# Modulation weights split into two float32r halves in pieces of 256 columns, the first gate weight fetched in that stage, and attention keys transposed in pairs

## The chip, the cores and the metric

The kernel runs on one core of a Trainium2 chip. A core has TensorE (PE, matrix products, with its weight loads shown as PEld), VectorE (DVE), ScalarE (ACT), GpSimd (POOL) and SyncE (SP), and 16 DMA engines. Each engine carries out its own list of instructions strictly in order and meets the others at semaphores. The metric is the device time of one execution in microseconds (us): lower is better. TensorE's granted clock is one of two levels, 1.2 or 2.4 GHz, and the profile shows it as a share of 2.4 (PEclk).

## The reference

One step of a decoder layer for 1024 prompt tokens and 8 sample tokens, width 1024. A conditioning vector gives six modulation vectors; the first two shift and scale the normalised input h, from which one wide projection gives all queries, keys, values and gate logits.

```python
mod = jnp.einsum('bd,de->be', jax.nn.silu(c), w['w_ada']) + w['b_ada']      # 9 rows x 6144
sh1, sc1, ga1, sh2, sc2, ga2 = jnp.split(mod[:, None, :], 6, axis=-1)
h = _rms(x, w['norm1_g']) * (1.0 + sc1) + sh1
z = h @ w['w_in']                                                          # 1944 + 2048 columns
...
ks = _rms(sk, knorm[1])                  # keys of the selected blocks, of the window, of the
kd = _rms(dk.reshape(...), w['diff_k_norm'])   # differential branch: each a normalised column range of z
...
x = x + ga1 * ((g_a * y_a + g_b * y_b) @ w['w_out'])
h2 = _rms(x, w['norm2_g']) * (1.0 + sc2) + sh2
x = x + ga2 * ((jax.nn.silu(u_gate) * u_val) @ w['w_ffn_out'])
```

All is float32. Where the kernel wants the precision of float32 at the rate of the one-pass type float32r, it splits an operand into a high part (its float32r copy) and a low part (the rest) and multiplies high and low apart.

## The kernel before, in words

The program is a row of stages, each a block in which every engine has its own instruction list; engines leave a block together.

1. `modulation_and_h`. SP loads w_ada in 12 pieces of 512 columns (2 MB each) into three buffers `wr`, then the 1944 first columns of w_in in 4 pieces. PE multiplies each piece in full float32 with the 9 transposed conditioning rows `cT` (line 213, 8 blocks of 128 rows), VectorE adds the bias into `mod` (L258), PE transposes the four 128-column parts (L205) and VectorE copies them to `modT` (L253). From piece 6 on, "units" are worked off between pieces, three per piece and 16 in all: PE transposes a 128x512 block of the normalised x (L228), ScalarE scales and shifts it into `hf` (L185), VectorE writes its high part `hT_hi` (L281) and its low part `hT_lo` (L283). ScalarE has nothing but the units, nine sums of squares (L174) and the issue of twenty small loads (`load_constants`, L1812 to L1820). At the end PE multiplies the 8 sample rows with the w_in pieces (L239) and VectorE copies the results to `zd` (L299).
2. `gates_and_decode`. POOL loads 16 gate weights of 128 columns, one after the other, into two buffers `raw` (L1994); VectorE splits each (L2315, L2317); PE multiplies (L2144), and the decode attention of the sample tokens is woven in.
3. `project_token_major`. PE multiplies h with the 1944 columns for the prompt; results go to `z`. POOL multiplies the differential queries with their gain (L378, L380).
4. `prepare_keys`. Six key ranges: VectorE multiplies a range with its inverse norm (`knorm`, L563), writes it twice side by side with the gain (`kdup`, L569), PE transposes eight 128x128 blocks (L538), ScalarE copies the high part of all 128 rows (L521), VectorE subtracts to get the low part in the lower 64 rows (L546). The compressed key `kc` goes through at the end.
5. `attention` and `tail` (output projection and feed-forward), which the change doesn't touch.

The order of the work in these stages is written out by hand in each engine's list; no scheduler moves anything.

Of the kernel before, what the change touches and what calls it, by code (L numbers as in the profile page):

```python
# [21 lines left out]
P = 128  # L22
# [29 lines left out]
MODC = 512  # L52
NMOD = 6 * D // MODC

# [43 lines left out]
def modulation_and_h(nc, io, g):  # L98


    ZC = 486
    NZ = ZW // ZC
    with Scope(nc, "mod") as s:

        wr = [s.sb(f"wr{i}", [P, KD, MODC]) for i in range(3)]
        c9 = s.sb("c9", [NC9, D])
        cT = s.sb("cT", [P, KD, NC9])
        mod = s.sb("mod", [NC9, 6 * D])
        x = s.sb("x", [P, TT, D])
        xs = s.sb("xs", [NDEC, D])  # L110
        junk = s.sb("junk", [P, D])
        ssq = s.sb("ssq", [P, TT + 1])
        rstd = s.sb("rstd", [P, TT + 1])
        gains = s.sb("gains", [16, P])
        hf = [s.sb(f"hf{i}", [P, 512]) for i in range(2)]
# [3 lines left out]
        pm = [s.ps(f"pm{i}", [NC9, MODC]) for i in range(3)]  # L119
        pt = [s.ps(f"pt{i}", [P, 512]) for i in range(3)]  # L120
        pq = s.ps("pq", [P, 4 * NC9])
        c_in, w_in, x_in, xs_in = s.sem("c_in"), [s.sem(f"w_in{i}") for i in range(3)], [s.pool_sem(f"x_in{t}") for t in range(TT)], s.pool_sem("xs_in")
        silu_done, cT_ps, cT_done = s.sem("silu"), s.sem("cT_ps"), s.sem("cT_done")
        mod_ps, mod_sb, modT_ps, modT_sb = (s.sem(n) for n in ("mod_ps", "mod_sb", "modT_ps", "modT_sb"))
        mod_out, z_sb = s.pool_sem("mod_out"), s.sem("z_sb")
        sq_done, std_done, rstd_done, xn_done = (s.sem(n) for n in ("sq", "std", "rstd", "xn"))
        coef, h_ps, h_sb, h_split, hs_ps, hs_st, g_ps = (s.sem(n) for n in ("coef", "h_ps", "h_sb", "h_split", "hs_ps", "hs_st", "g_ps"))
        ss0 = s.sem("ssq0")
        w_ada = io["w_ada"][0].rearrange("(k p) n -> p k n", p=P)
        w_z = io["w_in"][0].rearrange("(k p) n -> p k n", p=P)  # L130
        x_v = io["x_prompt"][0].rearrange("(t p) d -> p t d", p=P)

        FIRST = 6
        units = lambda n: range(max(0, 3 * (n - FIRST)), max(0, min(2 * KD, 3 * (n - FIRST) + 3)))
        with nc.Block() as block:

            @block.sync
            def _(sp):

                sp.dma_start(c9[0:NDEC, :], io["c_sample"]).then_inc(c_in, 16)  # L140
                sp.dma_start(c9[NDEC:NC9, :], io["c_prompt"]).then_inc(c_in, 16)
                sp.dma_start(mod[:], io["b_ada"].broadcast_to([NC9, 6 * D])).then_inc(c_in, 16)
                sp.dma_start(gains[0:8, :], io["norm1_g"][0].rearrange("(k p) -> k p", p=P)).then_inc(c_in, 16)
                sp.dma_start(gains[8:16, :], io["norm2_g"][0].rearrange("(k p) -> k p", p=P)).then_inc(c_in, 16)
                for n in range(NMOD + NZ):
                    if n >= 3:
                        sp.wait_ge(mod_ps, n - 2)
                    if n < NMOD:
                        sp.dma_start(wr[n % 3][:], w_ada[:, :, n * MODC:(n + 1) * MODC]).then_inc(w_in[n % 3], 16)
                    else:  # L150
                        c = (n - NMOD) * ZC
                        sp.dma_start(wr[n % 3][:, :, 0:ZC], w_z[:, :, c:c + ZC]).then_inc(w_in[n % 3], 16)

            @block.gpsimd
            def _(pool):

                pool.dma_start(xs[:], io["x_sample"].rearrange("b t d -> (b t) d")).then_inc(xs_in, 16)
                for t in range(TT):
                    pool.dma_start(x[:, t, :], x_v[:, t, :]).then_inc(x_in[t], 16)
                pool.wait_ge(mod_sb, NMOD)  # L160
                pool.dma_start(io["mod_d"][:], mod[:]).then_inc(mod_out, 16)
                pool.wait_ge(mod_out, 16)

            @block.scalar
            def _(act):
                act.wait_ge(c_in, 80)
                act.activation(c9[:], c9[:], ACT.Silu).then_inc(silu_done, 1)
                act.wait_ge(ss0, 1)
                act.wait_ge(xs_in, 16)
                act.activation(junk[0:NDEC, :], xs[:], ACT.Square, accum_out=ssq[0:NDEC, TT:TT + 1]).then_inc(sq_done, 1)  # L170
                for t in range(TT):
                    act.wait_ge(x_in[t], 16)
                    act.wait_ge(sq_done, t + 1)
                    act.activation(junk[:], x[:, t, :], ACT.Square, accum_out=ssq[:, t:t + 1]).then_inc(sq_done, 1)  # L174
                load_constants(act, io, g)
                act.wait_ge(rstd_done, 1)
                act.activation(rstd[:], rstd[:], ACT.Sqrt).then_inc(std_done, 1)

                for n in range(2 * KD):
                    k = n // 2  # L180
                    act.wait_ge(h_ps, n + 1)
                    act.wait_ge(coef, 1)
                    if n >= 2:
                        act.wait_ge(h_split, n - 1)
                    act.activation(hf[n % 2][:], pt[n % 3][:], ACT.Identity, bias=g.modT[:, k, NDEC:NC9],  # L185
                                   scale=aT[:, k, NDEC:NC9]).then_inc(h_sb, 1)

            @block.tensor
            def _(pe):
# [5 lines left out]
                pe.transpose(pt[0][:, 0:16], gains[:], g.ident[0:16, 0:16]).then_inc(g_ps, 1)  # L195
                pe.wait_ge(cT_done, 2)

                def mod_transposed(n):

                    pe.wait_ge(mod_sb, n + 1)  # L200
                    if n:
                        pe.wait_ge(modT_sb, n)
                    for q in range(4):
                        at = n * MODC + q * P
                        mm = pe.transpose(pq[:, q * NC9:(q + 1) * NC9], mod[:, at:at + P], g.ident[0:NC9, 0:NC9])  # L205
                    mm.then_inc(modT_ps, 1)

                for n in range(NMOD):
                    pe.wait_ge(w_in[n % 3], n // 3 * 16 + 16)
                    if n >= 3:  # L210
                        pe.wait_ge(mod_sb, n - 2)
                    for k in range(KD):
                        mm = pe.matmul(pm[n % 3][:], cT[:, k, :], wr[n % 3][:, k, :], start=(k == 0), stop=(k == KD - 1))
                    mm.then_inc(mod_ps, 1)
                    if n:
                        mod_transposed(n - 1)
                    if n == FIRST:
                        pe.wait_ge(xn_done, TT + 1)
                        for k in range(KD):
                            mm = pe.transpose(pc[:, k, 0:NDEC], xs[:, k * P:(k + 1) * P], g.ident[0:NDEC, 0:NDEC])  # L220
                        mm.then_inc(hs_ps, 1)

                    for u in units(n):
                        k, half = u // 2, u % 2
# [4 lines left out]
                        mm.then_inc(h_ps, 1)  # L229
                mod_transposed(NMOD - 1)  # L230
                pe.wait_ge(coef, 3)
                for n in range(NMOD, NMOD + NZ):
                    pe.wait_ge(w_in[n % 3], n // 3 * 16 + 16)
# [2468 lines left out]
```

## Time and profile before

| | us |
|---|---|
| time, median of 3 runs (lowest to highest) | 2142.87 (2142.08 to 2144.78) |
| the profiled execution's own time | 2140.83 |
| its span | 2139.0 |
| PE busy over the span | 2000.1 |
| DVE, ACT, POOL busy over the span | 1119.0, 634.9, 115.5 |
| mean granted TensorE clock | 0.969 |

The span is the stretch that the trace covers, and the profiled time lies 1.8 us above it. Busy time of an engine is summed over its instructions. For PE it is modelled from pipelined instructions: two that follow each other overlap, so that their spacing and not their own duration tells how long a row of them takes. The part of the program that the change touches is the first 148 us and the stretch from 680 to 710 us.

### The profile page before, as it was taken

What the parts mean: (1) busy time and instruction counts of PE and PEld (TensorE: products, weight loads), DVE (VectorE), ACT (ScalarE), POOL (GpSimd) and SP (SyncE); (2) the same over time, 40 slices, a digit from 0 to 9 for tenths busy, and PEclk for the clock granted to TensorE, in tenths of its full rate; (3) what the DMA queues carried; (4) which work ended last, traced back from release to release, by engine and by line L of the source; (5) the groups of instructions that cost most, each with busy time, mean ns of one, the idle gap of its engine ahead of it and who ended that gap; (6) DMA issues with size and microseconds to landing.
All of it is one profiled execution on the core that took longest, in us unless ns stands there. A gap on an engine that the chain in (4) does not pass through costs nothing. (4 is left out here: it accounts for less than half of the span.)

```text
span 2139.0 us, 34068 instructions
## 1 busy us (share of the span) xinstructions
PE 2000.1 (94%) x12752; PEld 1826.2 (85%) x12752; DVE 1119.0 (52%) x2497; ACT 634.9 (30%) x1249; POOL 115.5 (5%) x176
## 2 busy tenths in 40 slices
PE   5979999998997699999998999999999999999997
PEld 1328798787997588888888999899999999999997
DVE  0425233332252677777775545655555555655555
ACT  2113243331222466666564133311010111101011
POOL 1012010101300100000200000000000000000000
PEclk9989999999998799999899999999999999999999
DMA  9756463521101000000002540211011110111102
GB/s 326 255 185 201 140 180 96 158 88 38 51 26 64 0 2 1 1 1 1 1 1 70 177 148 21 86 34 59 29 59 41 47 59 29 59 29 59 39 0 80
DMA packets 134204, 157.46 MB, mean 74 GB/s; under 512 B 15619, under 2 KB 102499, under 8 KB 134036
## 3 DMA queue, kind: packets, MB, share of 16 engines
q1 hardware_dynamic: 120622, 129.97, 19.2%
q0 software_dynamic: 4832, 17.15, 2.6%
q10 hardware_dynamic: 8640, 8.89, 1.2%
q8 instruction: 68, 1.11, 0.2%
q14 instruction: 42, 0.34, 0.1%
HBM read 139.53 MB, written 18.54 MB: 74 GB/s over the span
## 5 line engine op out<-in xcount | busy, mean ns | idle before, releaser
L1761 DVE SCALAR_TENSOR_TENSOR l_x2T<-tail_bank,g_modT,l_x2T 128x344 f32<-128x344 f32 (+1 forms) x528 | 265.4, 566 | 102.0 <-PE tail_bank L1506 101.8
L1506 PE MATMUL tail_bank<-l_wo 128*128 128x344 f32 x1584 | 270.2, 319 | 2.8 <-DVE late_total_s L1767 2.8
L1506 PEld LDWEIGHTS tail_bank<-l_wo 128*128 128x128 f32 x1584 | 252.7, 188 | 3.3 <-issue 3.3
L1370 ACT ACTIVATE l_act<-tail_bank 128x344 f32<-128x344 f32 x66 | 30.2, 458 | 525.4 <-PE tail_bank L1488 525.4
L801 PE MATMUL nsa_out<-zs_z,nsa_probT 128*128 128x64 f32 (+1 forms) x1344 | 176.6, 277 | 5.8 <-DVE zs_z L957 5.6
L801 PEld LDWEIGHTS nsa_out<-zs_z,nsa_probT 128*128 128x128 f32 x1344 | 169.7, 199 | 7.6 <-DVE zs_z L957 7.5
L1488 PE MATMUL tail_bank<-late_words_hi,l_uhi 128*128 128x344 f32 x528 | 169.6, 321 | 4.0 <-DVE l_act L1745 4.0
L1488 PE MATMUL tail_bank<-late_words_lo,l_uhi 128*128 128x344 f32 x528 | 169.2, 321 | 0.0
L1488 PE MATMUL tail_bank<-late_words_hi,l_ulo 128*128 128x344 f32 x528 | 169.2, 320 | 0.0
L1488 PE MATMUL tail_bank<-late_words_lo,late_wo 128*128 128x344 f32 x528 | 169.1, 320 | 0.0
L1488 PE MATMUL tail_bank<-late_words_hi,l_wo 128*128 128x344 f32 x528 | 169.1, 320 | 0.0
L1488 PE MATMUL tail_bank<-late_words_hi,late_wo 128*128 128x344 f32 x528 | 168.8, 320 | 0.0
L897 ACT ACTIVATE nsa_prob<-nsa_prob,nsa_nmax 128x256 f32<-128x256 f32 (+7 forms) x192 | 142.8, 745 | 57.7 <-DVE nsa_nmax L1017 56.6
L1745 DVE TENSOR_TENSOR l_act<-tail_bank,l_act 128x344 f32<-128x344 f32 x66 | 34.1, 517 | 210.0 <-PE tail_bank L1488 208.8
L2144 PE MATMUL dec_gacc<-h_hT_hi,dec_whi 128*128 128x344 f32 x384 | 133.3, 347 | 11.0 <-DVE dec_wlo L2317 11.0
L2144 PE MATMUL dec_gacc<-h_hT_lo,dec_whi 128*128 128x344 f32 x384 | 125.4, 326 | 0.0
L2144 PE MATMUL dec_gacc<-h_hT_hi,dec_wlo 128*128 128x344 f32 x384 | 125.0, 326 | 0.0
L783 PE MATMUL nsa_tp<-g_ident,nsa_prob 128*128 128x128 f32 x672 | 109.3, 289 | 12.6 <-ACT nsa_probT L883 7.4
L883 ACT ACTIVATE nsa_probT<-nsa_tp 128x512 f32<-128x512 f32 (+3 forms) x160 | 82.2, 514 | 95.9 <-PE nsa_tp L783 95.1
L1488 PEld LDWEIGHTS tail_bank<-late_words_hi,l_uhi 128*128 128x128 f32 x528 | 99.8, 189 | 4.3 <-issue 4.2
L783 PEld LDWEIGHTS nsa_tp<-g_ident,nsa_prob 128*128 128x128 f32 x672 | 81.4, 147 | 23.9 <-ACT nsa_prob L897 8.0
L1488 PEld LDWEIGHTS tail_bank<-late_words_lo,l_uhi 128*128 128x128 f32 x528 | 99.8, 189 | 0.0
(470 smaller groups left out, 4135.7 us busy)
## 6 DMA issues: line engine op xcount, KB each, us to landing
mod_wr<-in_w_ada SPq DMA_DIRECT2D x12, 2048.0 KB, 8.9
kin_kin<-in_cache_kv SPq DMA_DIRECT2D x64, 256.0 KB, 3.5
late_gate<-in_w_ffn_in SPq DMA_DIRECT2D x22, 512.0 KB, 5.8
l_raw_o<-in_w_ffn_out SPq DMA_DIRECT2D x22, 512.0 KB, 3.6
late_raw<-in_w_ffn_in SPq DMA_DIRECT2D x22, 512.0 KB, 5.6
gate_d<-dec_gate ACTq DMA_DIRECT2D x48, 172.0 KB, 2.5
late_gate<-gate_d SPq DMA_DIRECT2D x8, 1032.0 KB, 5.3
dec_raw<-in_w_in POOLq DMA_DIRECT2D x16, 512.0 KB, 6.2
```

Source lines behind the costliest of these rows:

```text
L783: mm = pe.transpose(tp[gr][:, (q - 4 * gr) * P:(q - 4 * gr + 1) * P], probabilities(t)[:, q * P:(q + 1) * P], g.ident[:])
L801: mm = pe.matmul(out[jb.group % 2][:, jb.b, 0:w], probT[t % 2][:, q, :], g.z[:, jb.k0 // P + q, at:at + w], start=(q == 0), stop=(q == til ...
L883: act.activation(probT[t % 2][:, 0:n, :].rearrange("p a b -> p (a b)"), tp[0][:, 0:n * P], ACT.Copy).then_inc(tp_act, 1)
L897: act.activation(pr, pr, ACT.Exp, bias=negmax, scale=-1.0, accum_out=sums).then_inc(p_full, 1)
L1370: act.activation(sg[(j + c) % 2], pg[(j + c) % 2][:, 0:TCH], ACT.Silu).then_inc(silu_done, 1)
L1488: mm = pe.matmul(banks[b][:, 0:TCH], w[j][:, v * KD + k, :], h[:, k, tok(c)], start=(k == 0 and q == 0), stop=(k == KD - 1 and q == 2))
L1506: mm = pe.matmul(po[u % 4][:, 0:TCH], w[j][:, k * P:(k + 1) * P], a[j][:, tok(c)], start=(q == 0), stop=(q == 2))
L1745: dve.tensor_tensor(av[b], pv[b][:, 0:TCH], sg[b], ALU.mult).then_inc(a_done, 1)
L1761: mm = dve.scalar_tensor_tensor(out=here, in0=po[u % 4][:, 0:part_w(c)], scalar=g.modT[:, 5 * KD + k, NDEC:NC9], in1=here, op0=ALU.mult, o ...
L2144: mm = pe.matmul(gacc[G % 2][:, 0:TCH], x[n % 2][:, k, :], b[:, k, tok], start=(k == 0 and q == 0), stop=(k == KD - 1 and q == 2))
```

## The change

Modulation. A piece is now 256 columns (24 pieces of 1 MB, five buffers), and the w_in part is 8 pieces of 243 columns. ScalarE copies each piece to its high part `whi` (2048 elements a partition), VectorE subtracts 6 of 8 row blocks for the low part `wlo` and POOL the other two. `whi` and `wlo` have two buffers each. The conditioning's high and low part stand side by side in `c18` (18 columns), so that PE needs two float32r products per row block, 16 per piece. The 18 result rows are copied to `mod`, and a product with `pick` (two unit matrices on each other) adds the two halves while it transposes; the bias is added after that. The units come one per piece, from piece 11 on. Their low part moves from VectorE to POOL. The load of the constants stands after piece 9 on ScalarE. `mod` is no longer written to memory. SP fetches the first gate weight (`graw0`) at the end of the stage. Keys. Two ranges are handled side by side, which makes 3 rounds of transposes for 6; each half of the rows gives the high part of one key and the low part is written to the other half. The gain of the differential keys is multiplied into that of the queries.

```diff
+    WC = 256
+    NMOD = 6 * D // WC
+    ZC = ZW // 8
+    RAWS = 5
+    POOL_K = 6
+    RATE, UNIT0 = 8, 11
+        unit_at = lambda m: m - UNIT0 if 0 <= m - UNIT0 < 2 * KD else None
# SyncE
+                    if m >= RAWS:
+                        old = m - RAWS
+                        if old < NMOD:
+                            sp.wait_ge(lo_dve, old + 1)
+                            sp.wait_ge(lo_pool, old + 1)
+                        else:
+                            sp.wait_ge(z_ps, old - NMOD + 1)
...
+                sp.dma_start(g.graw0[:], w_all[:, :, C_M:C_M + P]).then_inc(g.graw_in, 16)
# GpSimd
+                for m in range(NMOD):
+                    pool.wait_ge(w_hi, m + 1)
+                    pool.tensor_tensor(wlo[m % 2][:, POOL_K:KD, :], wr[m % RAWS][:, POOL_K:KD, :], f32(whi[m % 2][:, POOL_K:KD, :]),
+                                       ALU.subtract).then_inc(lo_pool, 1)
+                    low_h(unit_at(m))
# ScalarE
+                def shifted(u):
+                    if u is not None:
+                        k = k_of(u)
+                        act.wait_ge(h_ps, u + 1)
...
+                        act.activation(hf[:, u % 3, :], pt[u % 3][:], ACT.Identity, bias=g.modT[:, k, NDEC:NC9],
+                                       scale=aT[:, k, NDEC:NC9]).then_inc(h_sb, 1)
...
+                for m in range(NMOD):
+                    loaded(act, m)
+                    if m >= 2:
+                        act.wait_ge(mod_ps, m - 1)
+                    act.activation(whi[m % 2][:], wr[m % RAWS][:], ACT.Copy).then_inc(w_hi, 1)
+                    if 1 <= m <= TT + 1:
...
+                        square(m - 1)
+                    if m == TT + 1:
+                        act.wait_ge(rstd_done, 1)
+                        act.activation(rstd[:], rstd[:], ACT.Sqrt).then_inc(std_done, 1)
+                        load_constants(act, io, g)
+                    shifted(unit_at(m))
# TensorE
+                for m in range(NMOD):
+                    pe.wait_ge(lo_dve, m + 1)
+                    pe.wait_ge(lo_pool, m + 1)
...
+                    for k in range(KD):
+                        for q, b in enumerate((whi, wlo)):
+                            mm = pe.matmul(pm[m % 3][:], c18[:, k, :], b[m % 2][:, k, :], start=(k == 0 and q == 0), stop=(k == KD - 1 and q == 1))
+                    mm.then_inc(mod_ps, 1)
+                    if m:
+                        mod_transposed(m - 1)
...
+                    turned(unit_at(m))
# VectorE
+                for m in range(NMOD):
+                    dve.wait_ge(w_hi, m + 1)
+                    dve.tensor_tensor(wlo[m % 2][:, 0:POOL_K, :], wr[m % RAWS][:, 0:POOL_K, :], f32(whi[m % 2][:, 0:POOL_K, :]),
+                                      ALU.subtract).then_inc(lo_dve, 1)
+                    if m >= 1:
+                        mod_copied(m - 1)
+                    if m >= 2:
+                        mod_biased(m - 2)
...
+                    high_h(unit_at(m))
# gates_and_decode
-                load_weights(0)
+                    if n == 0:
+                        dve.wait_ge(g.graw_in, 16)
# prepare_keys, TensorE and the low part
+                for i in range(3):
...
+                        mm = pe.transpose(pk[i % 2][:, t * P:(t + 1) * P], kn[i % 2][:, t].rearrange("p a b -> p (a b)"), g.ident[:])
+                own, other = upper[i % 2], upper[1 - i % 2]
+                dve.tensor_tensor(g.kk[i][other, :], pk[i // 2 % 2][own, :], f32(g.kk[i][own, :]), ALU.subtract).then_inc(klo, 1)
```

ScalarE's list before, from the end of the constants: behind them stand the root for the norms and then nothing but the sixteen units (L185, `hf`).

```order
L1818 DMA c_pe<-in_nsa_cmp_pe 32x64
L1819 DMA c_wcol<-in_nsa_cmp_wk 32x1
L1820 DMA c_wcol<-in_nsa_cmp_wv 32x1
L177 ACT_TABLE_LOAD
L177 ACTIVATE mod_rstd<-mod_rstd 128x9
L185 ACTIVATE mod_hf<-mod_pt,g_modT,mod_aT 128x512 x16
```

ScalarE's list now, from the end of the constants: the copies (L224, `whi`) of pieces 10 and 11, unit 0 (L214), the copy of piece 12, unit 1, and so on.

```order
L1908 DMA c_wcol<-in_nsa_cmp_wk 32x1
L1909 DMA c_wcol<-in_nsa_cmp_wv 32x1
L224 ACTIVATE mod_whi0<-mod_wr0 128x2048
L224 ACTIVATE mod_whi1<-mod_wr1 128x2048
L214 ACTIVATE mod_hf<-mod_pt0,g_modT,mod_aT 128x512
L224 ACTIVATE mod_whi0<-mod_wr2 128x2048
L214 ACTIVATE mod_hf<-mod_pt1,g_modT,mod_aT 128x512
L224 ACTIVATE mod_whi1<-mod_wr3 128x2048
L214 ACTIVATE mod_hf<-mod_pt2,g_modT,mod_aT 128x512
```

What moved: the units stood alone, and now the copy of every piece from 12 on stands behind the unit of the piece before it. The copies are new.

TensorE's list before, around the first units: a piece's products (L213), its transposes (L205), and three units of four transposes each (L228).

```order
L213 MATMUL mod_pm<-mod_wr,mod_cT 9x512 x8
L205 MATMUL mod_pq<-g_ident,mod_mod 128x9 x4
L228 MATMUL mod_pt<-g_ident,mod_x 128x128 x12
L213 MATMUL mod_pm<-mod_wr,mod_cT 9x512 x8
L205 MATMUL mod_pq<-g_ident,mod_mod 128x9 x4
```

TensorE's list now, at unit 0: the end of the products of piece 11 (L276), the products with `pick` (L256), the unit (L266), and the first products of piece 12.

```order
L276 MATMUL mod_pm2<-mod_whi0,mod_c18 18x256
L276 MATMUL mod_pm2<-mod_wlo0,mod_c18 18x256
L256 MATMUL mod_pq<-mod_pick,mod_mod1 128x9 x2
L266 MATMUL mod_pt0<-g_ident,mod_x 128x128 x4
L276 MATMUL mod_pm0<-mod_whi1,mod_c18 18x256
L276 MATMUL mod_pm0<-mod_wlo1,mod_c18 18x256
```

A unit still stands behind the products of its piece, but these now wait for both low parts, which are made from ScalarE's copy.

## Rows read from the trace of the kernel before

**Rows 1.** Windows of the first stage: busy us (count) per engine, PEclk, DMA share, GB/s.
```profile
20.00:30.00 10.00, 6.24 (x12) 1.21 (x13) 0.00 (x0) 3.45 (x6) 0.00 (x0) 1.00 1.04 387
...
90.00:100.00 10.00, 10.00 (x36) 3.26 (x35) 4.00 (x9) 2.23 (x3) 0.00 (x0) 1.00 0.74 261
```

**Rows 2.** Waits from 0 to 150 us; then those of SP's queue.
```profile
DVE mod_mod L258 <- PE mod_pm L213: 71.0, 11, 21.2
...
PE mod_pm L213 <- DMA mod_wr<-in_w_ada: 12.8, 1, 12.8
...
SPq L149 <- PE mod_pm L213: 70.6, 9, 12.2
```

**Rows 3.** Timeline of the first stage: start us, us, engine, line, operation.
```profile
22.67 1.06 ACT L174 ACTIVATE mod_junk<-mod_x 128x1024 f32<-128x1024 f32 x1 [0.81 <-DMA mod_x<-in_x_prompt]
...
24.73 0.40 ACTq L1812 DMA_DIRECT2D c_gain<-in_nsa_q_norm  x1
...
35.16 1.28 ACT L177 ACT_TABLE_LOAD   x1 [9.29 <-issue]
...
68.65 7.04 PE L213 MATMUL mod_pm<-mod_wr,mod_cT 128*9 128x512 f32 x16
...
120.33 0.66 PE L228 MATMUL mod_pt<-g_ident,mod_x 128*128 128x128 f32 x4
...
121.02 0.78 ACT L185 ACTIVATE mod_hf<-mod_pt,g_modT,mod_aT 128x512 f32<-128x512 f32 x1 [5.91 <-PE mod_pt L228]
...
121.33 26.25 PE L239 MATMUL mod_pm<-mod_wr,mod_hs 128*8 128x486 f32 x64
...
121.83 0.43 DVE L281 CAST h_hT_hi<-mod_hf 128x512 fp32r<-128x512 f32 x1 [0.96 <-ACT mod_hf L185]
...
147.61 0.65 DVE L299 COPY dz_zd<-mod_pm 8x486 f32<-8x486 f32 x1 [5.87 <-PE mod_pm L239]
```

**Rows 4.** Timeline of the next stage's start: ScalarE, VectorE, two neighbouring products of TensorE.
```profile
148.57 1.82 ACT L2069 ACTIVATE dec_sq<-dz_zd 8x1944 f32<-8x1944 f32 x1 [26.78 <-PEq L135]
...
156.59 0.69 DVE L2315 CAST dec_whi<-dec_raw 128x1024 fp32r<-128x1024 f32 x1 [8.32 <-DMA dec_raw<-in_w_in]
...
159.62 0.49 PE L2144 MATMUL dec_gacc<-h_hT_hi,dec_whi 128*128 128x344 f32 x1
...
159.91 0.49 PE L2144 MATMUL dec_gacc<-h_hT_hi,dec_wlo 128*128 128x344 f32 x1
```

**Rows 5.** Chain of waits late in the program: start us, us, what.
```profile
2093.61 3.79 PE tail_bank L1488 x24
```

**Rows 6.** Windows where TensorE works in bursts, in the key stage and behind it.
```profile
688.00:710.00 22.00, 11.25 (x49) 8.89 (x49) 18.01 (x22) 6.15 (x6) 0.00 (x0) 0.58 0.00 0
...
712.00:722.00 10.00, 8.10 (x34) 7.20 (x35) 4.15 (x11) 2.97 (x5) 3.52 (x7) 0.50 0.00 0
```

**Rows 7.** Timeline: subtractions and products of two operands on VectorE and POOL.
```profile
592.23 2.86 DVE L423 TENSOR_TENSOR h_zlo<-h_zraw,h_zhi 128x2592 fp32r<-128x2592 f32 x1
...
569.41 1.05 POOL L378 TENSOR_TENSOR zs_z<-zs_z,at_rs 128x512 f32<-128x512 f32 x1 [52.73 <-DVE at_rs L441]
```

**Rows 8.** Timeline where POOL and VectorE meet; then VectorE's line over the whole trace.
```profile
1031.20 3.21 POOL L747 TENSOR_TENSOR zs_z<-zs_z,c_subln 128x1024 f32<-128x1024 f32 x1
...
1032.46 2.10 DVE L1052 TENSOR_SCALAR at_tcmp<-at_tcmp 128x256 f32<-128x256 f32 x1
...
L1052 DVE TENSOR_SCALAR at_tcmp<-at_tcmp x8: 281/283/2102, 715.5 to 1092.7; 128x256 f32<-128x256 f32 x8
```

**Rows 9.** Timeline of the key stage on VectorE.
```profile
698.96 0.69 DVE L563 TENSOR_TENSOR keys_knorm<-zs_z,at_rs 128x512 f32<-128x512 f32 x1
...
702.20 0.69 DVE L563 TENSOR_TENSOR keys_knorm<-zs_z,at_rs 128x512 f32<-128x512 f32 x1
...
708.53 0.15 DVE L575 RECIPROCAL keys_kcs<-keys_kcs 32x1 f32<-32x1 f32 x1
...
709.90 0.19 DVE L584 TENSOR_TENSOR at_kkc<-keys_pkc,at_kkc 64x32 fp32r<-64x32 f32 x1
```

More of the change, by code:

```diff
@@ L188, in _ @@
+                for m in range(NMOD, NMOD + NZ):
+                    shifted(unit_at(m))
             @block.tensor
@@ L194, in _, with mod_transposed, turned @@
                 mm.then_inc(cT_ps, 1)
-                pe.transpose(pt[0][:, 0:16], gains[:], g.ident[0:16, 0:16]).then_inc(g_ps, 1)
+                pe.wait_ge(rows_in, 48)
+                pe.transpose(pt[0][:, 0:64], rows64[:], g.ident[0:64, 0:64]).then_inc(r_ps, 1)
                 pe.wait_ge(cT_done, 2)
[L198 to L205, printed above, removed]
-                    mm.then_inc(modT_ps, 1)
[L208 to L224, printed above, removed]
+                pe.wait_ge(picked, 1)
+                pe.wait_ge(r_done, 2)
+                def mod_transposed(m):
+                    pe.wait_ge(mod_sb, m + 1)
+                    if m:
+                        pe.wait_ge(modT_sb, m)
+                    for q in range(2):
+                        mm = pe.matmul(pq[:, q, :], mod[m % 2][:, q * P:(q + 1) * P], pick[:], start=True, stop=True)
+                    mm.then_inc(modT_ps, 1)
+                def turned(u):
+                    if u is not None:
+                        half, k = half_of(u), k_of(u)
+                        pe.wait_ge(xn_done, 1 + 4 * (half + 1))
                         if u >= 3:
@@ L579, in _ @@
                 dve.tensor_tensor(kcd[:], kc[:].unsqueeze(1).broadcast_to([32, 2, HD]),
[L580 to L581 removed]
+                                  g.gain[0:32, 1:2, :].broadcast_to([32, 2, HD]), ALU.mult).then_inc(kcd_done, 1)
+                for i in range(2):
+                    low(dve, i)
+                dve.wait_ge(kc_ps, 1)
                 dve.tensor_copy(g.kkc[:], pkc[:]).then_inc(cs, 1)
@@ L584, in _ @@
                 dve.tensor_tensor(g.kkc[HD:P, :], pkc[HD:P, :], f32(g.kkc[HD:P, :]), ALU.subtract).then_inc(cs, 1)
+                for i in range(2, 6):
+                    low(dve, i)
 def key_chunks(n):
@@ L1836, in gates_and_decode @@
     with Scope(nc, "dec") as s:
-        raw = [s.sb(f"raw{i}", [P, KD, P]) for i in range(2)]
+        raw = [g.graw0, s.sb("raw1", [P, KD, P])]
         whi = [s.sb(f"whi{i}", [P, KD, P], F32R) for i in range(2)]
```

299 lines of the change are left out of this document (162 added, 137 removed).

## The prediction

> **What bounds the kernel now.** I read the windows first: through the first stage TensorE is busy in every window once the weights are there, at the fast clock, while VectorE, ScalarE and the DMA engines have room (0.74 of a DMA engine's time at 90 us) [rows 1]. The waits say the same from the other side: VectorE and SP's loads wait for TensorE's products, and TensorE waits only once, 12.8 us for its first weights [rows 2]. The timeline gives the pace: the 8 row blocks of a 512-column piece, two passes each, take 7.04 us [rows 3]. The stage's last copy starts at 147.61 us [rows 3]; then the next stage waits 8.32 us for its first weight [rows 4]. These two, and the key stage, are what the change touches. Everything else I take as unchanged, because TensorE fills it.
>
> **The change, part by part.** I follow the new lists through the first stage with durations from rows, and compare the end with 147.6 us.
>
> *Prices.* ScalarE's copy has 2048 elements a partition; 1944 took 1.82 us [rows 4], so 1.9 us. VectorE's subtraction has 6x256 = 1536 elements; 2592 took 2.86 us [rows 7], so 1.75 us with the fixed part kept. POOL's has 512: two operands of that size took 1.05 us [rows 7], and I take 1.1. Both are set free by the same copy. Do they run beside each other? They don't [rows 8]: POOL's product beginning at 1031.20 us ended at 1034.41, and a VectorE instruction that begins inside it took 2.10 us where its median is 0.283 and ended within 0.2 us of it. So I add them: 2.85 us, with 1.75 as the lower bound. The Trainium skill, "GPSIMD Engine Reference", section "Key points", says that GpSimd shares its SBUF interfaces with VectorE and contends with VectorE instructions that have two SBUF inputs, which these subtractions are; it gives no amount. Without contention each period below would be 1.1 us shorter; with the row's it is as I have it.
>
> TensorE now has 16 one-pass products of 256 columns. At the fast clock 24 products of 344 columns take 3.79 us [rows 5], 158 ns each, so 256 columns cost some 120 ns and a piece 1.9 us. At the slow clock two neighbours of 344 columns start 0.29 us apart [rows 4], so 213 ns for 256 and a piece 3.4 us. Before, half a 512-column piece cost 3.5 us of TensorE. The unit's four transposes took 0.69 us until ScalarE could start (120.33 to 121.02), ScalarE 0.78, VectorE's high part 0.43 [rows 3]. At the slow clock I take 1.1 us for the transposes. The two small products with `pick` I put at 0.25, and each hand-over between engines at 0.05 to 0.2.
>
> *Pieces 0 to 9.* x and weights share the DMA engines, which move 387 GB/s [rows 1]. x (4.2 MB) comes in larger rows and gets most of it, so the first 1 MB piece lands at about 17.5 us (before, the first 2 MB kept TensorE waiting for 12.8 us [rows 2]). From then on a piece takes 2.7 us to load. The work takes longer: with two buffers for the halves, piece m's copy waits for the products of piece m-2, so two pieces take at least copy, subtractions, products and hand-overs: 1.9+2.85+1.9+0.4 = 7.1 us fast, 8.6 slow, or 3.6 to 4.3 us a piece. ScalarE's own load, copy and sum of squares (1.06 us and its read [rows 3]), is 3.1 and hides. The copy of piece 2 can start near 26, that of piece 9 near 53.
>
> *Constants.* ScalarE issues the twenty loads between 24.73 and 35.16 us: 10.4 us [rows 3]. Before, ScalarE then waited for norms anyway. Now they stand behind the root after piece 9 and ahead of the copy of piece 10, on which VectorE, POOL and TensorE wait. Nothing hides them but what TensorE still has of piece 9. Root at 59, copy 10 from 69. The copy of piece 11, its subtractions, unit 0 and the sample rows' transposes then bring the end of the copy of piece 12 to 86 us (77 to 88).
>
> *Pieces 12 to 23.* This is the step on which the result hangs. The copy of piece m+1 stands behind unit u(m) on ScalarE; the unit waits for its transposes, which on TensorE stand behind the products of piece m; these wait for both subtractions of piece m, which wait for the copy of piece m. All in one ring, nothing overlaps, five weight buffers don't help. A period is copy 1.9, subtractions 2.85, products 1.9 or 3.4, `pick` 0.2, transposes 0.7 or 1.1, unit 0.8, hand-overs 0.35: 8.7 us at the fast clock, 10.6 at the slow one. Which clock? TensorE would be busy 2.8 of 8.7 us or 4.7 of 10.6. In the key stage it was busy 11.25 of 22 us in such bursts, at a granted clock of 0.58; in the window behind, 8.10 of 10 at 0.50 [rows 6]. So mostly slow: I take 10.2. The Trainium skill, "TensorE: Matmul & The Clock Gate", Part 1, says that the throttled state is the default and activity releases it; by that alone each burst starts slow and a period is 10.6, 4 us more in all, and [rows 6] agree with it. From the copy of piece 12 to that of 23 there are 11 periods, 112 us (96 to 117). Another 9.5 us (8 to 10) bring the last products, unit 12 and the last `mod` rows: the w_in products start at 86+112+9.5 = 207.5.
>
> *w_in.* Same columns in smaller pieces: 26.3 us as before [rows 3], plus three units of 0.7 and 2 us until the clock is fast. They take the raw weights, loaded ahead, and nothing of ScalarE. The stage's last copy starts at 238 us: 90.4 us later than before.
>
> *First gate weight.* It is requested before the last five w_in pieces are multiplied and there in time. VectorE's 8.32 us wait [rows 4] goes, and VectorE and TensorE start some 7.7 us sooner (156.59 against the 148.9 at which VectorE enters the stage). What is late next are the norms of the new queries, which move up by about 6.5. A shorter pause may keep TensorE at the fast clock, worth up to 2. I take 8 (6 to 10). The second weight, now POOL's first issue, has the time of the first one before and is needed only when TensorE is through the first one.
>
> *Keys.* Rounds were 3.24 us apart on VectorE (698.96 to 702.20) [rows 9]. Three of six go: 9.7 us. The compressed key's tail (708.53 to 710.09, 1.6 us) moves under the pairs. The low parts are still six, and ScalarE's copies too, but the writes twice over are gone. I take 12 (8 to 14). The one product that folds the gain into the queries is 64 columns wide and beside TensorE's work, and no copy of `mod` to memory costs nothing: its wait was hidden behind TensorE's w_in products.
>
> *Sum.* 90.4 - 8 - 12 = +70.4 us. The profiled execution took 2140.83 us, so 2211.2. The median of the runs is 2.0 above it: **2213 us**.
>
> **Rivals.** *TensorE stays at the fast clock* in the ring. For it: it had the fast clock in this stage before [rows 1]. Against: it never paused there, and the bursts of [rows 6]. Period 8.7 and 3 us less at start and end of the ring: 82+96+8+28.5 = 214.5, +67-20 = +47, 2190 us. *VectorE and POOL do overlap*: the row that shows them apart is of another pair of instructions. Period 9.3 slow and less in the first pieces: about 80+102+9.5+30.5 = 222, +74-20, 2197; with the fast clock too, 2172. *Faster than before*: the units find their transposes ready and the ring doesn't close, so that the two-buffer pace of 3.6 us holds to the end. 26+22x3.6+10.4 = 115.6, six for the last piece, 28 for w_in: 150, +2.4-20, or 2125 us. It decides at a period of 3.8 us, where the stage ends at 168 and the 20 us of the other parts pay for it. For it: all loads of the single engines are under 3.8. Against: the written order, in which the transposes can't be ready. Transfers aren't a rival: 37 MB at 387 GB/s are 97 us.
>
> **How the numbers follow.** Forecast (ring, mostly slow clock, POOL and VectorE one after the other) 0.56, own range 2200 to 2230; fast clock 0.21; overlap 0.17; faster 0.05; and 0.01 that parts cancel. The low end 2177 leaves out the faster case and part of the overlap with a fast clock; the high end is a period of 10.7, a stage end at 247, gains of 13: +86, 2229, and I go to 2231 for hand-overs at their upper end. Within 0.2% (4 us) is about what a measurement can't tell from no change; slower by more 0.94, same 0.01, faster 0.05.
>
> **What would show it.** In the new profile: copies of pieces 12 to 23 about 10 us apart, each behind a unit; ScalarE, VectorE, POOL and TensorE each idle over half of that time; a clock near 0.5 to 0.6 from 70 to 205 us; POOL's and VectorE's subtractions not side by side; 10 us of ScalarE without work behind piece 9; SP waiting for low parts with all buffers full; the key stage some 12 us shorter and the wait for the first gate weight gone. The forecast is wrong if the copies follow each other at under 8.7 us, or if a unit's transposes come ahead of its piece's products. If the period is right and the total isn't, the first pieces or the clock are mis-sized.

## The result and the profile after

| | before | after |
|---|---|---|
| median of 4 runs each, us (lowest to highest) | 2142.47 (2139.24 to 2144.78) | 2220.31 (2217.97 to 2221.99) |
| the profiled execution's own time, us | 2140.83 | 2221.99 |
| its span, us | 2139.0 | 2219.8 |
| mean granted TensorE clock | 0.969 | 0.943 |

The changed kernel is slower: ratio 1.0364, 95% interval 1.0346 to 1.0382, or 78 us. 2213 us was forecast, from 2177 to 2231, with 0.94 on slower. The windows of the first stage, columns as in [rows 1], show what became of a full TensorE:

```profile
90.00:100.00 10.00, 4.46 (x24) 3.09 (x24) 5.74 (x9) 2.57 (x2) 3.97 (x3) 0.67 0.31 105
120.00:140.00 20.00, 9.12 (x48) 6.28 (x48) 4.81 (x9) 5.15 (x4) 7.84 (x5) 0.67 0.33 106
220.00:240.00 20.00, 20.00 (x101) 8.90 (x100) 3.12 (x8) 1.55 (x2) 2.53 (x2) 1.00 0.45 133
```

From 120 to 140 us PE is busy 9.12 of 20 us where it was 10.00 of 10 in [rows 1], DVE 4.81, ACT 5.15, POOL 7.84, the DMA engines 0.33. Nothing is near its limit, and the clock is 0.67 where it was 1.00. Every engine idles over half of the time, so they seem to wait for each other in turn. The waits of the first 250 us say in which order (us in total, times, longest):

```profile
ACT mod_hf L214 <- PE mod_pt L266: 116.1, 16, 10.9
POOL h_hT_lo L186 <- DVE h_hT_hi L332: 95.6, 16, 9.4
DVE h_hT_hi L332 <- ACT mod_hf L214: 79.0, 16, 6.3
PE mod_pm L276 <- issue: 78.6, 15, 12.8
```

ScalarE waits for the units' transposes 116.1 us in all. TensorE's own wait is listed as "issue", which means that this view names no releaser for it; the timeline below does: its first product starts at 132.25, 0.1 us behind the end of POOL's subtraction (129.31 + 2.83). SP's queue, which waited for TensorE's products in [rows 2], waits for the low parts, with all five buffers full:

```profile
SPq L156 <- POOL mod_wlo L190: 163.8, 23, 14.9
```

One turn of the ring, in the timeline of the changed kernel, from the copy of one piece to the next:

```profile
127.33 1.90 ACT L224 ACTIVATE mod_whi<-mod_wr 128x2048 fp32r<-128x2048 f32 x1
...
127.97 1.28 POOL L186 TENSOR_TENSOR h_hT_lo<-mod_hf,h_hT_hi 128x512 fp32r<-128x512 f32 x1 [5.99 <-DVE h_hT_hi L332]
129.26 1.76 DVE L347 TENSOR_TENSOR mod_wlo<-mod_wr,mod_whi 128x1536 fp32r<-128x1536 f32 x1 [1.37 <-ACT mod_whi L224]
129.31 2.83 POOL L190 TENSOR_TENSOR mod_wlo<-mod_wr,mod_whi 128x512 fp32r<-128x512 f32 x1
...
132.25 0.37 PE L276 MATMUL mod_pm<-mod_whi,mod_c 128*18 128x256 f32 x1 [5.63 <-issue]
...
135.62 0.61 PE L256 MATMUL mod_pq<-mod_pick,mod_mod 18*128 18x9 f32 x4
136.16 0.66 PE L266 MATMUL mod_pt<-g_ident,mod_x 128*128 128x128 f32 x4
136.86 0.78 ACT L214 ACTIVATE mod_hf<-mod_pt,g_modT,mod_aT 128x512 f32<-128x512 f32 x1 [7.63 <-PE mod_pt L266]
137.54 1.90 ACT L224 ACTIVATE mod_whi<-mod_wr 128x2048 fp32r<-128x2048 f32 x1
```

Read from start to start, the turn is copy 1.93, both subtractions 2.99, 16 products 3.37, `pick` 0.54, four transposes 0.70, unit 0.68: 10.21 us. Each waits for the one before; the small copies and h's halves lie beside it. TensorE's products start 0.21 us apart, which is its slow clock, but the four transposes behind them take 0.66 us, as they did at the fast clock in [rows 3].

The ends of the stretches that the sum was made of are in these lines of the same timeline (the copy of piece 9 and the root; unit 0 and the copy of piece 12; the last `pick` products and the w_in products; the stage's last copy, [rows 3] before):

```profile
55.94 1.91 ACT L224 ACTIVATE mod_whi<-mod_wr 128x2048 fp32r<-128x2048 f32 x1 [1.53 <-PE mod_pm L276]
...
61.48 0.21 ACT L231 ACTIVATE mod_rstd<-mod_rstd 128x9 f32<-128x9 f32 x1 [1.29 <-DVE mod_rstd L358]
...
85.96 0.78 ACT L214 ACTIVATE mod_hf<-mod_pt,g_modT,mod_aT 128x512 f32<-128x512 f32 x1 [10.92 <-PE mod_pt L266]
86.64 1.90 ACT L224 ACTIVATE mod_whi<-mod_wr 128x2048 fp32r<-128x2048 f32 x1
...
210.28 0.78 PE L256 MATMUL mod_pq<-mod_pick,mod_mod 18*128 18x9 f32 x4 [1.82 <-DVE g_modT L322]
...
211.00 4.87 PE L296 MATMUL mod_pm<-mod_wr,mod_hs 128*8 128x243 f32 x16
...
240.91 0.40 DVE L374 COPY dz_zd<-mod_pm 8x243 f32<-8x243 f32 x1 [2.88 <-PE mod_pm L296]
```

The copy of piece 23 starts at 198.93 us, eleven turns behind 86.64. The stage's last copy is 93.3 us later than in [rows 3]. Something else shows in the waits of the same 250 us, at the very start:

```profile
PE mod_pt L245 <- DMA mod_rows<-in_b_ada: 15.8, 1, 15.8
DVE g_gT L310 <- PE mod_pt L245: 15.6, 1, 15.6
```

The rows of the bias stand in the queue behind the first two weight pieces. TensorE transposes them before its first product, and VectorE waits for that ahead of its first subtraction. So the copy of piece 0 ends at 14.9 us, but its subtraction on VectorE starts only at 22.60 and its products at 24.66.

The first gate weight follows, where VectorE waited 8.32 us [rows 4], the keys' last pair, and the first transposes of the queries behind the key stage:

```profile
241.63 0.69 DVE L2406 CAST dec_whi<-dz_graw 128x1024 fp32r<-128x1024 f32 x1 [0.32 <-PEq L144]
...
243.65 0.42 PE L2232 MATMUL dec_gacc<-h_hT_hi,dec_whi 128*128 128x344 f32 x1 [2.77 <-DVE dec_wlo L2408]
...
780.43 4.98 DVE L627 TENSOR_TENSOR at_kkd<-keys_pk,at_kkd 64x1024 fp32r<-64x1024 f32 x4
...
787.99 1.97 PE L924 MATMUL nsa_sc<-g_ident,nsa_qd 128*128 128x128 f32 x8 [6.15 <-POOL nsa_qd L820]
```

The first gate product was at 158.60 us and is at 243.65: 85.0 later, so 8.3 of the 93.3 are won there. The key stage's first instruction on VectorE was at 680.00 and is at 768.09, 88.1 later; the queries' transposes were at 712.24 and are at 787.99, 75.8 later: 12.3 us won. At the end of the span the difference is 80.8.

### The profile page after: what moved, and what is told of

It reads as the page before. It is cut to its first block and busy times, and to the rows that moved or that the text cites. A ratio compares the mean times of both kernels' runs of the same rounds, so it can differ in the third digit from the quotient of the medians.

```text
span 2219.8 us, 34859 instructions
## 1 busy us (share of the span) xinstructions
PE 2005.5 (90%) x13032; PEld 1877.6 (85%) x13032; DVE 1153.5 (52%) x2531; ACT 678.3 (31%) x1273; POOL 197.3 (9%) x214
## 5 line engine op out<-in xcount | busy, mean ns | idle before, releaser
L276 PE MATMUL mod_pm<-mod_whi,mod_c 128*18 128x256 f32 x192 | 71.1, 379 | 89.0 <-issue 78.6
L276 PEld LDWEIGHTS mod_pm<-mod_whi,mod_c 128*18 128x18 f32 x192 | 25.6, 133 | 101.4 <-issue 85.8
```

Source lines behind the costliest of these rows:

```text
L276: mm = pe.matmul(pm[m % 3][:], c18[:, k, :], b[m % 2][:, k, :], start=(k == 0 and q == 0), stop=(k == KD - 1 and q == 1))
```

## The experiments

Each ratio is to the kernel before, timed in the same session, with its 95% interval. Differences in us are between medians, unless the text says that they are read from a trace.

**The ring, opened: units one piece later.** ScalarE, VectorE and POOL work off the unit of the piece before, so its transposes are ready.

```diff
-                    shifted(unit_at(m))
+                    shifted(unit_at(m - 1))
# and the same for high_h on VectorE and low_h on GpSimd, behind the last piece too
```

> The changed kernel with one edit: ScalarE, VectorE and POOL take unit u one piece later than TensorE transposes it, so that the copy of the next piece no longer stands behind transposes that wait for its predecessor. Ring theory: the 12 ring periods of 10.2 us fall to the load of the engines. VectorE's and POOL's two-operand work one after the other (1.76 + 1.07 + 1.27) and VectorE's casts and copies (0.43 + 0.55) make 5.1 us, TensorE at the slow clock 4.8. So about 5 us a period, 60 us less: 2160 us (2145 to 2175). Rival, that the stage is slow because each piece costs too much on one engine or in transfers: the period stays over 9 us and the time within 5 us of 2220. Rival, that the clock and not the order sets it: period near 8.7, 2202.

Measured: 2154.31 us (2150.06 to 2160.74), ratio 1.0065 (1.0043 to 1.0087). 66 of the 78 us are gone by the order of three short instructions, which lies in the range of the ring theory (2145 to 2175) and away from both rivals. The stage's last copy starts at 171.44 instead of 240.91. In the timeline the copies now come two by two:

```profile
109.31 1.91 ACT L224 ACTIVATE mod_whi<-mod_wr 128x2048 fp32r<-128x2048 f32 x1
...
111.25 1.76 DVE L347 TENSOR_TENSOR mod_wlo<-mod_wr,mod_whi 128x1536 fp32r<-128x1536 f32 x1 [1.37 <-ACT mod_whi L224]
111.29 2.84 POOL L190 TENSOR_TENSOR mod_wlo<-mod_wr,mod_whi 128x512 fp32r<-128x512 f32 x1
...
112.31 1.90 ACT L224 ACTIVATE mod_whi<-mod_wr 128x2048 fp32r<-128x2048 f32 x1
...
113.34 1.08 DVE L332 CAST h_hT_hi<-mod_hf 128x512 fp32r<-128x512 f32 x1
114.34 1.75 DVE L347 TENSOR_TENSOR mod_wlo<-mod_wr,mod_whi 128x1536 fp32r<-128x1536 f32 x1
114.50 2.72 POOL L186 TENSOR_TENSOR h_hT_lo<-mod_hf,h_hT_hi 128x512 fp32r<-128x512 f32 x1 [0.37 <-DVE h_hT_hi L332]
117.18 1.26 POOL L190 TENSOR_TENSOR mod_wlo<-mod_wr,mod_whi 128x512 fp32r<-128x512 f32 x1
...
119.60 1.90 ACT L224 ACTIVATE mod_whi<-mod_wr 128x2048 fp32r<-128x2048 f32 x1
```

Two pieces take 10.3 us where one took 10.2; over pieces 12 to 23 it is 5.17 us a piece (76.06 to 132.88), 5.1 expected. POOL's subtraction of 512 elements is 1.26 us when VectorE is idle (117.18) and 2.84 when it starts with VectorE's of 1.76 (111.29); VectorE's copy of 0.43 takes 1.08 when it starts inside POOL's (113.34).

**Constants first.** The twenty loads stand ahead of the first copy on ScalarE.

```diff
                 act.activation(c9[:], c9[:], ACT.Silu).then_inc(silu_done, 1)
+                load_constants(act, io, g)
...
-                        load_constants(act, io, g)
```

> The changed kernel with the load of the constants right behind the first activation on ScalarE, where it waits for its first weight piece anyway, in place of behind the root after piece 9. Stall theory: the 9.6 us that ScalarE waited there go and nothing takes their place, since five weight pieces lie ready by then: 2210 us (2207 to 2213). Rival: the twenty small transfers now collide with x and the first pieces, the first copy of a piece comes 2.4 us or more later and the gain is given back: 2217 or more.

Measured: 2215.72 us (2215.35 to 2218.88), ratio 1.0346 (1.0329 to 1.0363). That lies between what the theory and the rival gave. Piece 10 is copied at 63.33 instead of 71.33 and the stage ends 8.8 us sooner (232.10), but the first copies start 2 to 3 us later (15.08 for 13.00, 24.40 for 21.26), as the rival said, and of the 8.8 us some 4.6 are left in the median. So moving the constants is worth 8.8 us inside the stage and about half of it in the whole program; where the other half goes was not looked for.

**Low parts of the weights on VectorE alone.** POOL keeps the low parts of h.

```diff
-    POOL_K = 6
+    POOL_K = 8
# GpSimd's subtraction of the weights and the waits for lo_pool are gone
```

> The changed kernel with VectorE making the whole low part of a piece (2048 elements) and POOL none. If VectorE and POOL can't work on two operands at one time, VectorE alone (about 2.3 us) is shorter than the two one after the other (2.83 us): 0.5 us less in each ring period and half of it in the first pieces, some 8 us: 2212 us (2208 to 2216). If they do work side by side and POOL is only slow by itself, VectorE's 2.3 us still ends before POOL's 2.83 did, and the time is the same, but POOL's other subtraction (512 elements, 1.27 us with VectorE idle) shows what it needs alone. The rival that overlapping was worth 0.5 us a piece gives 2227.

Measured: 2213.57 us (2209.31 to 2214.71), ratio 1.0333 (1.0316 to 1.0350). The total is as expected, its place is not. VectorE alone needs

```profile
103.24 2.29 DVE L342 TENSOR_TENSOR mod_wlo<-mod_wr,mod_whi 128x2048 fp32r<-128x2048 f32 x1 [1.37 <-ACT mod_whi L220]
```

2.29 us for all 2048 elements, where the two engines together needed 2.99. But the copies of pieces 12 and 23 start at 81.40 and 193.10, still 10.15 us a turn; most of the 0.6 us that each turn should have lost shows on TensorE, from its first product to the unit: 5.0 us in this turn (105.59 to 110.62), 4.6 in the one above, at a clock of 0.61 from 80 to 200 us where it was 0.67. In three of the eleven turns the transposes were slow too (1.11 us for 0.66), and these took 10.6 us. What was won, 5.2 us, was won ahead of the ring (81.40 for 86.64). That giving a quarter of the work to a second engine costs time is shown for the subtraction itself (2.99 us for 2.29) and for the whole kernel (6.7 us).

**The keys alone,** in the kernel before.

```diff
+                for i in range(3):
...
+                own, other = upper[i % 2], upper[1 - i % 2]
+                dve.tensor_tensor(g.kk[i][other, :], pk[i // 2 % 2][own, :], f32(g.kk[i][own, :]), ALU.subtract).then_inc(klo, 1)
# and the readers of the keys; modulation and gates as before
```

> The kernel before with the pairs of keys alone (the key stage and the folded gain of the changed kernel). Key theory: the key stage is 12.3 us shorter, as it was in the changed kernel's trace (from the first product of the compressed keys to the first transposes of queries 32.2 us before, 19.9 after), of which a slower clock behind it gives back 0 to 4: 2130 to 2134 us. Rival, that the attention stage behind it waits for something else and takes it all back: 2139 or more.

Measured: 2128.61 us (2126.69 to 2131.66), ratio 0.9936 (0.9920 to 0.9953): 14.3 us faster, a little below the 2130 to 2134 that were expected. In the trace the key stage, from VectorE's first instruction to the queries' first transposes, takes 19.6 us (682.20 to 701.82) where it took 32.2 (680.00 to 712.24): 12.6 us less.

**The first gate weight alone,** in the kernel before.

```diff
+                sp.dma_start(g.graw0[:], w_z[:, :, C_M:C_M + P]).then_inc(g.graw_in, 16)
...
-                load_weights(0)
```

> The kernel before with one part of the change alone: the first gate weight is fetched at the end of the first stage, and VectorE no longer waits 8.3 us for it. In the changed kernel TensorE's first gate product came 8.3 us earlier against the stage's end, but only 5.3 us of it were left where the gate stage ends. If the rest goes the same way here: 2137.5 us (2135 to 2139). Rival, the 3 us were lost only because the changed kernel enters the stage with another clock and state of the queries: 2134.5 us.

Measured: 2133.76 us (2128.66 to 2138.57, 10 runs), beside 2141.73 for the kernel before; ratio 0.9968 (0.9951 to 0.9985). 8.0 us less by the medians, 6.9 by the ratio. That is nearer to the rival's number, though the interval (3 to 10 us) does not exclude 5.3, and the trace speaks for 5.3: the first gate product starts at 151.30 instead of 158.60, 7.3 us sooner, but the key stage only 5.1 us sooner (674.86 for 680.00). Between the two this run does not decide.

**Keys and gate weight, modulation as before.**

```diff
# both edits above in one kernel
```

> The kernel before with two parts of the change: keys in pairs and the first gate weight fetched early; the modulation as it was. If the parts are independent, the keys' 14.3 us and the gate's 5.3 add: 2123 us (2121 to 2126). Rival: the key stage's gain holds what the gate part would also give, since TensorE's clock falls in both pauses, and the sum is 2127 us or more.

Measured: 2122.90 us (2118.26 to 2124.61), ratio 0.9914 (0.9881 to 0.9947). This version is faster than both kernels, by 19 and 97 us. In the trace the parts add: the query transposes are at 694.15 us, 7.7 before those of the keys alone. The interval of the whole (11 to 25 us) is too wide to say so of the times, and it does not exclude the rival's 2127.

**All three mends in one,** with the whole change.

```diff
# shifted, high_h and low_h of unit_at(m - 1); load_constants first; POOL_K = 8
```

> All of the change, with the three edits of the runs before in one: units one piece later (alone 2154.3 us), constants first (alone 4.6 us), low parts of the weights on VectorE alone. With the ring open, theory one says that VectorE and POOL, one after the other, set the pace: 2.3 + 0.43 + 1.27 us and hand-overs, 4.3 us a piece where it was 5.15, 10 us over 12 pieces, so 2154.3 - 4.6 - 10 = 2140 us (2136 to 2145). Rival, the two buffers of the halves set it (copy, subtraction, products of 3.4 us at the slow clock, two pieces per turn): then VectorE's saving is worth half as much and less, and the time is 2146 us or more.

Measured: 2135.82 us (2131.21 to 2139.51, 10 runs), ratio 0.9972 (0.9957 to 0.9987). The total is just below what theory one gave, but its pace was not met: the copies of pieces 12 to 23 are 4.9 us apart (67.52 to 121.17), mostly still two by two, as the rival has it. More than expected was won ahead of them (67.52 for 76.06 with the units late alone). The stage's last copy starts at 160.63, still 13.0 us after [rows 3], and the time is 12.9 us above the version with the old modulation. So the pieces of 256 columns, mended, still lose 13 us.

**Three buffers for the halves** instead of two, in the version with all three mends.

```diff
-    RAWS = 5
+    RAWS = 3
+    HB = 3
-                    if m >= 2:
-                        act.wait_ge(mod_ps, m - 1)
-                    act.activation(whi[m % 2][:], ...
+                    if m >= HB:
+                        act.wait_ge(mod_ps, m - HB + 1)
+                    act.activation(whi[m % HB][:], ...
```

> As the run before it, and three buffers instead of two for the high and low halves (three for the raw weights instead of five, the same memory). If two buffers set the pace of pieces 0 to 9 (4.3 us a piece measured, where ScalarE's load is 3.1 and VectorE's 2.3), these go down to some 3.3 us a piece and the time is 10 us below the run before, about 2131 us; from piece 10 on VectorE and POOL would set the pace and nothing changes. Rival: the early pieces are held by the DMA transfers or by the single hand-overs: no change, within 3 us of the run before.

Measured: 2139.00 us (2136.72 to 2139.76, 10 runs), ratio 0.9989 (0.9977 to 1.0001). That is 3.2 us above the run before, so nothing was won, as the rival said. ScalarE's waits for TensorE ahead of its copies became waits for transfers, and the pieces came no sooner:

```profile
28.46 1.92 ACT L222 ACTIVATE mod_whi<-mod_wr 128x2048 fp32r<-128x2048 f32 x1 [0.83 <-DMA mod_wr<-in_w_ada]
...
34.31 1.91 ACT L222 ACTIVATE mod_whi<-mod_wr 128x2048 fp32r<-128x2048 f32 x1 [2.90 <-DMA mod_wr<-in_w_ada]
```

Three raw buffers are part of this edit, so it does not say what eight buffers of each kind would give.

**The ring opened on TensorE's side.** The transposes of a unit come ahead of its piece's products, and the units stay where the change had them; constants first and low parts on VectorE alone, as before.

```diff
                 for m in range(NMOD):
+                    if m > UNIT0:
+                        turned(unit_at(m))
                     pe.wait_ge(lo_dve, m + 1)
```

> The changed kernel with constants first and low parts on VectorE alone as in the run that took 2135.8 us, but the ring is opened in another way: from piece 12 on TensorE makes a unit's transposes ahead of its piece's products, and the units stay where they were on the other engines. Theory one: in the run before, ScalarE waited 43 us for transposes that stood behind slow products, so the two-piece turn held 1.1 us of transposes more than it need; the turn is now copy 1.9, subtraction 2.3, products up to 3.4, hand-overs 0.4, or 4.0 us a piece, and VectorE with POOL behind it allows 4.3 where 4.7 was measured: 5 us less, 2131 us (2127 to 2134). Rival: TensorE at the slow clock carries 4.8 us a piece (products 3.4, the two small ones 0.3, transposes 1.1) in whatever order: 2136 us, within 3.

Measured: 2135.81 us (2134.97 to 2147.63, 10 runs), ratio 0.9992 (0.9977 to 1.0007). The time is the rival's, its reason is not: TensorE had the fast clock (1.00 from 84 to 125 us), and the pace is the 4.3 us of theory one, 84.94 to 123.50 for nine pieces:

```profile
102.20 1.91 ACT L221 ACTIVATE mod_whi<-mod_wr 128x2048 fp32r<-128x2048 f32 x1
...
102.87 0.41 DVE L329 CAST h_hT_hi<-mod_hf 128x512 fp32r<-128x512 f32 x1
...
103.35 1.29 POOL L185 TENSOR_TENSOR h_hT_lo<-mod_hf,h_hT_hi 128x512 fp32r<-128x512 f32 x1 [2.97 <-DVE h_hT_hi L329]
...
104.14 2.65 DVE L344 TENSOR_TENSOR mod_wlo<-mod_wr,mod_whi 128x2048 fp32r<-128x2048 f32 x1 [0.87 <-ACT mod_whi L221]
...
106.44 1.91 ACT L221 ACTIVATE mod_whi<-mod_wr 128x2048 fp32r<-128x2048 f32 x1
```

VectorE's subtraction is listed from 104.14 but takes 2.65 us instead of 2.29: it gets going near the end of POOL's, 104.64. From there one engine or the other is at work all the time (2.15, then 0.83 with the small copies, then 1.29): 4.27 us, the pace. What it won there it had lost at the start, where the copy of piece 12 came at 75.04 instead of 67.52, behind unit 0 and its transposes.

**The same with a third buffer for the high half.**

```diff
-    RAWS = 5
+    RAWS = 4
# whi[m % 3], and the copy waits for mod_ps >= m - 2
```

> As the run before it, and three buffers for the high half (two for the low, four raw ones). Theory one: VectorE and POOL, one after the other, set the pace then, and a third buffer gives nothing: within 3 us of the run before. Rival: the two-piece turn of the high half still set it; then the pace goes from 4.3 towards 4.0 us and the time is 4 us or more below.

Measured: 2135.58 us (2129.30 to 2141.95, 10 runs), ratio 0.9979 (0.9960 to 0.9997). There is no change of the median, and the pace is again 4.27 us (92.00 to 117.64 for six pieces). VectorE with POOL sets it, not the buffers. Ahead of the ring the third buffer did help: the copy of piece 12 is at 69.15 for 75.04, and the stage's last copy at 154.21 for 160.09. But the execution that was profiled is also the fastest of the ten, so this is not shown for the others.

**Filling TensorE's pauses.**

```diff
+                    if m >= 3:
+                        pe.wait_ge(mod_sb, m - 2)
+                    if m > UNIT0:
+                        for _ in range(12):
+                            pe.matmul(pm[m % 3][:, 0:P], g.ident[:, 0:2 * NC9], g.ident[:], start=True, stop=True)
                     pe.wait_ge(lo_dve, m + 1)
```

> The changed kernel as it is, with 12 products of 128 columns, whose results nobody reads, put ahead of the products of each piece from 12 on. They lie in the 5.6 us in which TensorE waits for the halves (2.6 us of them at the fast clock, 5.3 at the slow one). If the slow clock comes from TensorE's pauses, it goes back to fast, products take 1.9 instead of 3.4 us, the ring 8.9 instead of 10.2 us, and 11 turns give 14 us: 2206 us (2200 to 2211). Rival: the clock does not rise with them, and the time is 2220 us or up to 10 above.

Measured: 2222.07 us (2220.32 to 2222.66), ratio 1.0376 (1.0356 to 1.0396). As a mend it failed, and the expected 2206 was missed by 16 us. As a measurement it is useful, since single turns fell on either side. Windows of three turns, from copy to copy:

```profile
107.30:116.10 8.80, 7.12 (x53) 5.45 (x51) 2.59 (x4) 2.54 (x3) 4.11 (x2) 0.90 0.31 104
116.10:124.90 8.80, 5.85 (x51) 4.68 (x48) 2.59 (x4) 2.58 (x3) 4.11 (x2) 1.00 0.36 118
124.90:135.10 10.20, 7.25 (x50) 5.44 (x48) 2.59 (x4) 2.54 (x3) 4.12 (x2) 0.83 0.35 119
```

With the products at the fast clock (117 ns apart) a turn is 8.80 us; with the products slow (213 ns apart) it is 10.2. Of the eleven turns three were fast, one took 11.0, and then seven in a row were slow: there the clock was up while the fillers ran (24 passes in 2.79 us from 134.37) and down when the real products came (213 ns apart from 140.11). Why it fell there is open.

## Why the prediction was right

The mechanism was the one that was forecast: one ring through all engines, which opening it by hand confirmed. The parts follow in the order of the prediction.

*Prices.* The copy takes 1.90 us (1.9 said) and VectorE's subtraction 1.76 (1.75). Products are 213 ns apart at the slow clock (213 said) and 117 at the fast one (120). POOL's 512 elements take 1.27 us alone (1.1 said) and 2.83 beside VectorE. That the two do not run beside each other is shown by the change's own pair, and by the run with VectorE alone. The Trainium skill, "GPSIMD Engine Reference", "Key points", says that GpSimd contends for its SBUF interfaces with VectorE instructions that have two SBUF inputs. The trace agrees, and adds the amount: POOL's time grew by 1.56 us beside a VectorE instruction of 1.76, which is close to one waiting for the other.

*First pieces.* Inside the stage this is the term that was mis-sized most. The first copy starts at 13.00 (17.5 said), yet the third at 28.33 (26): VectorE and TensorE waited for the bias rows until 22 us, which the prediction does not have. What the wait cost was not isolated. From there on all is 2 to 3 us late: piece 9 at 55.94 (53), the root at 61.48 (59), the copy of piece 10 at 71.33 (69), the end of the copy of piece 12 at 88.54 (86).

*Constants.* ScalarE stands 9.8 us from 61.49 to 71.33, and 10.4 was said. Moving the loads freed 8.8 in the stage.

*The ring.* A turn takes 10.21 us, 112.3 in all; 10.2 and 112 were said. That this is so exact is luck: 10.2 was a choice between two sums, 8.7 and 10.6, and two terms were off against each other, since the four transposes ran at the fast clock (0.70, 1.1 said) and `pick` took 0.54 (0.2 said). The granted clock from 80 to 200 us was 0.67, above the 0.5 to 0.6 that was named as a sign. The bound for the fast clock is confirmed by the filled kernel: 8.80 us for the fast turn, where the rival had 8.7. The Trainium skill, "TensorE: Matmul & The Clock Gate", Part 1, has the throttled state as the default; by that alone a turn is 10.6. The products agree with it, the transposes behind them do not.

*End of the stage.* From the end of the last copy (200.83) to the w_in products it is 10.2 us, and 9.5 was said; of this TensorE waits 1.8 us for VectorE, which has the last `mod` rows to write first (210.28). The w_in products take 29.9 us (30.5 said). The 2 us in it for the slow clock at their start come from no row of the kernel before; the first 16 products took 4.87 us and the next 16 took 3.45, so it was 1.4. The stage is 93.3 us longer where 90.4 was said, and the 2.9 us are made of +2.5 up to piece 12, +0.3 in the ring, +0.7 and -0.6.

*Gate weight.* It won 8.3 us at the first gate product, and 8 was said. The 148.9 us in that working stands in no row; by [rows 4] the wait begins at 148.27. 3 of the 8.3 us were gone again by the key stage (88.1 behind). Alone it gave 8.0 by the medians and 5.1 at the key stage of its trace.

*Keys.* They won 12.3 us in the stage, and 12 was said; alone 12.6 in the stage and 14.3 in the median.

*What was left out.* 93.3 - 8.3 - 12.3 is 72.7, and the spans differ by 80.8: 3 us go before the key stage, 5 behind it. In the 20 us from the query transposes on, the clock was lower than before (0.50 where it was 0.64 from 712 us), which is seen but whose price was not isolated. Keys and gate weight together, with modulation as it was, gave 18.8; 93.3 less 18.8 is 74.5 against 77.8 measured. The 3 us between them lie within that run's interval, so the sum is closed no better than to some 7 us. The span grew by 80.8 us where 70.4 was said: 2.9 us more in the stage, 8 us behind the first gate product and the keys that no term had, less 0.6 us that these two gave beyond what was said. So the 8 us are the largest miss of the sum, and their cause stays open.

*Rivals.* TensorE at the fast clock (2190): all or nearly all of its products were slow in each of the eleven turns of the change, and its price is right. Overlap of VectorE and POOL (2197): refuted. Faster (2125): its condition, transposes that are ready, was made by hand, and gave 2154.3 and with the other mends 2135.8; not even then the 3.6 us a piece it assumed, since VectorE and POOL need 4.3. The prediction says that this rival decides at 3.8 us a piece, with the stage ending at 168. That is a slip: by its own terms 3.8 us give 26 + 83.6 + 10.4 + 6 + 28 = 154, and 168 belongs to 4.4 us. The runs fit 4.4: at 4.3 the time was 2135.8, 0.9992 of the kernel before.

## What to carry to other kernels

Before splitting work over more engines, write down the ring: if an instruction on the engine that starts each piece waits for something that stands behind the last engine's work on the same piece, all loads add up, and here five full weight buffers did not help; taking it one piece later was worth 66 us. Where TensorE is the limit, two float32r passes instead of a full float32 product pay only if no other engine then needs longer for a piece: here 3.5 us of TensorE a piece gave way to 4.3 us of VectorE and POOL. Measure each part of a change by itself: two of the three were worth 19 us, and the third hid it.

## What the runs showed that was not expected

- VectorE alone made the low part of a piece in 2.29 us, both engines together needed 2.99: a second engine made the pair slower by 0.7 us.
- An instruction of VectorE can be listed as running while it waits for POOL (2.65 us for 2.29, 1.08 for 0.43), so a busy VectorE beside POOL is overstated.
- Work that nobody needs raised TensorE's mean clock from 0.67 to 0.84 from 80 to 200 us and made the kernel no faster: the clock was up at the wrong time. The mean of a window does not tell at which clock the work on the path ran; the spacing of the products does.
